# Feed-forward passes of a two-block model by one level of Strassen's scheme, with the down products as a second phase

### What does this kernel compute?

```python
def swiglu(h, w_in, w_out):
    g, u = jnp.split(h @ w_in, 2, axis=-1)
    return (jax.nn.silu(g) * u) @ w_out
...
        x = x + g2 * rmsnorm(swiglu(modulate(x, norm_g[l, 2], sh2, sc2), ffn_w_in[l], ffn_w_out[l]),
                             norm_g[l, 3])
        if need_ctx:
            ctx = ctx + cg1 * rmsnorm(y_ctx, norm_g[l, 1])
            ctx = ctx + cg2 * rmsnorm(swiglu(modulate(ctx, norm_g[l, 2], csh2, csc2), ffn_w_in[l],
                                             ffn_w_out[l]), norm_g[l, 3])
```

### What does the change do?

In slices 1 to 10 of each pass, the product of the two token tiles with the gate and up weights is one of 2 x 2 blocks (tokens by two tiles, inputs by two halves, outputs by gate and up), and is made from seven block products and sums of blocks (Strassen's scheme in Winograd's form) instead of eight products. Slice 0 stays as it was. VectorE makes the sums of the weight blocks (in SBUF, per slice) and of the activations (once per pass), and puts the products together out of PSUM. The turned activations of all 11 slices are kept, and the down products follow as a second phase: blocks are two token tiles by two halves of a slice by two halves of the output, and each of the seven products is added up over the 11 slices in a bank of its own. VectorE adds the banks to the output `ff_y` in SBUF, from which the update of the residual then reads it. Weights come in that order, first gate and up of all slices, then down. The first weights of the experts are fetched after the first half of the convolution's weights, once the third pass's update is done; before, their loads stood behind the last feed-forward weights in the queue. Several semaphores elsewhere are merged into one with other counts. Lines that are taken away in the feed-forward functions stand in the kernel above, and are left out here.

```diff
+        def ff_banks_of(i):
+            return 2 * (1 - i % 2), 2 * (1 - i % 2) + 1
+        FF_LAST_BANK = {"p6": 4, "p2": 5, "p5": 0, "p3": 1, "p7": 2, "p4": 3}
+        ff_filled = {}
+        FF_TAIL = 3
...
+                n.block += 2
+                for i in range(NFF):
+                    for s, at in zip(n.slots(2), (i * EH, i * EH + D_FF)):
+                        fill(s, columns(wi, at // EH, kmajor))
+                        ff_free[s] = (block_done, n.block) if i == 0 else (sem("ff_products"), ff_units_done(n.ff, i))
+                for j in range(NFF):
+                    (s,) = n.slots(1)
+                    fill(s, wo[j * EH:(j + 1) * EH, :].rearrange("(p j) n -> p (j n)", j=2))
+                    ff_free[s] = (sem("ff_products"), ff_down_done(n.ff, j))
+                n.ff += 1
...
             def first_experts_ahead():
-                sp.wait_ge(x_updated, 10)
+                sp.wait_ge(x_updated, 12)
                 experts_ahead(0)
             def experts(l, ahead=None):
@@ -697,12 +720,13 @@
             n.pos = OUT_AT
             stream([columns(I["attn_w_out"][0], j, pmajor) for j in range(4)], 2)
             ffn(1)
-            first_experts_ahead()
             w = I["conv_in_w_2"][0]
             for c in range(4):
                 for part in range(3):
                     stream([columns(w, 4 * part + c, kmajor)], 2)
+                if c == 1:
+                    first_experts_ahead()
...
+            def ff_product(out, lhsT, rhs, opens=False):
+                for k in range(KC // 2):
+                    m = pe.matmul(out, lhsT(k), rhs(k), start=opens and k == 0, stop=k + 1 == KC // 2, skip_group_check=True)
+                return m
+            def mlp(col0):
+                f, tp0, gu0 = n.ff, n.tp + 4, n.gu
+                strassen = FF_UNITS * f
                 assert gu0 % 2 == 0
...
+                def tile(t, k0):
+                    return lambda k: hT[:, k0 + k, col0 + t * P:col0 + (t + 1) * P]
+                def h_sum(q):
+                    return lambda k: ff_h_sums[:, q, k * P:(k + 1) * P]
+                def turn(i, bank):
+                    if i == 0:
+                        pe.wait_ge(gu_evacuated, gu0 + 2)
+                    else:
+                        pe.wait_ge(hid_done, strassen + i)
+                    pe.wait_ge(tp_evacuated, tp0 + i - 1)
                     for j in range(2):
                         for t in range(2):
+                            m = pe.transpose(ps[:, bank, j * EH + t * P:j * EH + (t + 1) * P], ff_hid[:, t, j::2], ident[:, :])
                     m.then_inc(tp_full, 1)
...
+                def turn_bank(i):
+                    return 6 + (tp0 + i) % 2
+                for i in range(1, NFF):
+                    m0 = strassen + i - 1
+                    g, u = n.slots(2)
+                    filled(g)
+                    filled(u)
+                    ff_filled[f, i] = [(slot_filled[s], 16 * used[s]) for s in (g, u)]
+                    x, y = ff_banks_of(i)
+                    x_lo, x_hi, y_lo, y_hi = (ps[:, b, EH * e:EH * (e + 1)] for b in (x, y) for e in range(2))
+                    def chunk(v, k0):
+                        return lambda k: v[:, (k0 + k) * EH:(k0 + k + 1) * EH]
+                    t1, t2, t4 = ff_weight_sums_of(i)
+                    gate_w, up_w = ring[:, g, :], ring[:, u, :]
+                    if i == 1:
                         pe.wait_ge(x_updated, n.x)
...
+                    if i >= 3:
+                        pe.wait_ge(sem("ff_c"), 2 * (strassen + i - 2))
+                    ff_product(x_lo, tile(0, 0), chunk(gate_w, 0), opens=True)
+                    if i == 1:
+                        pe.wait_ge(sem("ff_sums"), FF_SUMS * f + 1)
+                    pe.wait_ge(sem("ff_weights"), FF_WEIGHTS * f + 2 * i - 1)
+                    ff_product(x_hi, h_sum(1), chunk(t2, 0)).then_inc(products_done, 1)
+                    ff_product(y_lo, h_sum(0), chunk(t1, 0), opens=True)
+                    pe.wait_ge(sem("ff_weights"), FF_WEIGHTS * f + 2 * i)
+                    ff_product(y_hi, tile(1, KC // 2), chunk(t4, 0)).then_inc(products_done, 1)
+                    pe.wait_ge(sem("ff_u"), 2 * m0 + 1)
+                    ff_product(x_lo, tile(0, KC // 2), chunk(gate_w, KC // 2))
+                    turn(i - 1, turn_bank(i - 1))
+                    ff_product(x_hi, h_sum(2), chunk(up_w, 0)).then_inc(products_done, 1)
+                    pe.wait_ge(sem("ff_taken"), FF_TAKEN * f + 2 * i)
+                    ff_product(y_lo, h_sum(3), chunk(up_w, KC // 2)).then_inc(products_done, 1)
+                down_slots = n.slots(NFF)
+                bank_of = {"p1": 13 - turn_bank(NFF - 1), **FF_LAST_BANK}
+                def down_product(name, j):
+                    w = ring[:, down_slots[j], :]
+                    t1, t2, t4 = ff_down_sums_of(j)
+                    lhsT, rhs = {"p1": (ff_hidT[:, j, 0, 0:P], w[:, 0:512]),
+                                 "p2": (ff_hidT[:, j, 1, 0:P], w[:, 1024:1536]),
+                                 "p3": (ff_hid_sums[:, j, 3, :], w[:, 1536:2048]),
+                                 "p4": (ff_hidT[:, j, 1, P:2 * P], t4),
+                                 "p5": (ff_hid_sums[:, j, 0, :], t1),
+                                 "p6": (ff_hid_sums[:, j, 1, :], t2),
+                                 "p7": (ff_hid_sums[:, j, 2, :], w[:, 512:1024])}[name]
+                    return pe.matmul(ps[:, bank_of[name], :], lhsT, rhs, start=j == 0, stop=j + 1 == NFF, skip_group_check=True)
+                def down_ready(j):
+                    filled(down_slots[j])
+                    ff_filled[f, "down", j] = [(slot_filled[down_slots[j]], 16 * used[down_slots[j]])]
+                    pe.wait_ge(sem("ff_weights"), FF_WEIGHTS * f + 2 * FF_UNITS + j + 1)
+                    pe.wait_ge(sem("ff_sums"), FF_SUMS * f + 2 + j)
+                early, late = ("p6", "p2", "p5", "p3", "p1"), ("p7", "p4")
+                pe.wait_ge(sem("ff_c"), 2 * (strassen + FF_UNITS - 1))
+                pe.wait_ge(tp_evacuated, tp0 + NFF - 1)
+                for j in range(2):
+                    down_ready(j)
+                    for name in early:
+                        down_product(name, j)
+                turn(NFF - 1, turn_bank(NFF - 1))
+                for j in range(2):
+                    for name in late:
+                        m = down_product(name, j)
+                    m.then_inc(products_done, 1)
+                for j in range(2, NFF - FF_TAIL):
+                    down_ready(j)
+                    for name in early + late:
+                        m = down_product(name, j)
+                    m.then_inc(products_done, 1)
+                for j in range(NFF - FF_TAIL, NFF):
+                    down_ready(j)
+                for name in ("p1", "p6", "p2", "p5", "p3", "p7", "p4"):
+                    for j in range(NFF - FF_TAIL, NFF):
+                        m = down_product(name, j)
+                        if j + 1 == NFF or name == "p4":
+                            m.then_inc(products_done, 1)
+                pe.wait_ge(sem("ff_summed"), 2 * f + 1)
+                n.ff += 1
+                n.x += 2
...
+                def second_sigmoid(i):
+                    act.wait_ge(sem("ff_c"), 2 * (strassen + i) - 1)
+                    nc.scalar.activation(ff_sig[:, 1, :], ff_c21, ACT.Sigmoid).then_inc(sem("ff_sig"), 1)
                 for t in range(2):
+                    act.wait_ge(block_done, b0 + 1 + t)
+                    nc.scalar.activation(ff_sig[:, t, :], ps[:, 4 + t, 0:EH], ACT.Sigmoid).then_inc(sem("sig_ready"), 1)
+                for i in range(1, NFF):
+                    m0 = strassen + i - 1
+                    x, y = ff_banks_of(i)
+                    if i >= 2:
+                        second_sigmoid(i - 1)
+                    act.wait_ge(products_done, ff_units_done(f, i - 1) + 1)
+                    nc.scalar.copy(ff_p1, ps[:, x, 0:EH]).then_inc(sem("ff_taken"), 1)
+                    act.wait_ge(products_done, ff_units_done(f, i - 1) + 2)
+                    if i >= 2:
+                        act.wait_ge(sem("ff_hid"), m0)
+                    nc.scalar.copy(ff_p5, ps[:, y, 0:EH]).then_inc(sem("ff_taken"), 1)
+                    turned_back(i - 1)
+                    act.wait_ge(sem("ff_u"), 2 * m0 + 2)
+                    nc.scalar.activation(ff_sig[:, 0, :], ps[:, x, 0:EH], ACT.Sigmoid).then_inc(sem("ff_sig"), 1)
+                second_sigmoid(NFF - 1)
+                turned_back(NFF - 1)
+                n.ff += 1
+                n.block += 2
+                n.gu += 2
+                n.tp += NFF
+                tell.told["sig_ready"] = tell.told.get("sig_ready", 0) + 2
+                tell.told["tp_evacuated"] = n.tp
+                if ahead:
+                    nc.scalar.preload_act_table(ACT.Sqrt)
+                    for _ in ahead:
                         root_of_norm()
...
```

(211 more changed lines are left out.)

228 lines of the change are left out of this document (65 added, 163 removed).

### What does the profiler show before the change?

The page is one execution under the profiler, slowest core; times in us unless marked ns, Lnnn a source line. Parts: engine busy times, 40 slices in busy tenths (PEclk is TensorE's granted clock), DMA queues, the critical chain, the costliest instruction groups (busy, mean ns, idle before and its releaser), DMA issues.

```text
span 2882.4 us, 33862 instructions
## 1 busy us (share of the span) xinstructions
PE 2476.9 (86%) x13694; PEld 1325.9 (46%) x13694; DVE 815.2 (28%) x1716; ACT 446.2 (15%) x843; POOL 201.3 (7%) x265
## 2 busy tenths in 40 slices
PE   6998997999999997899989877667699988777676
PEld 4454555444444444444476433232287944323222
DVE  3155637410120045300034211111167652011111
ACT  1032222110010013200110200000123421000001
POOL 3122111200010010000020000000000010000000
PEclk9999999999999999999999998988899989889888
DMA  8576569254354442253654899999942258999997
GB/s 277 208 241 243 206 238 364 95 174 146 131 197 148 158 154 98 80 176 131 233 187 146 318 417 395 421 421 421 393 144 73 64 201 349 407 393 415 421 415 320
DMA packets 265449, 722.16 MB, mean 251 GB/s; under 512 B 15312, under 2 KB 149104, under 8 KB 211952
## 3 DMA queue, kind: packets, MB, share of 16 engines
q1 hardware_dynamic: 252352, 692.10, 63.4%
q0 software_dynamic: 12976, 28.31, 2.9%
HBM read 719.17 MB, written 1.18 MB: 250 GB/s over the span
## 4 chain that ended last, share of the span: by engine, by line
PE 63%; issue 16%; DMA 12%; DVE 6%; ACT 2%; SPq 1%; POOL 0%; DVEq 0%; ACTq 0%; POOLq 0%
PE ps L935 23%; DMA ring<-in_moe_w_up 8%; PE ps L1048 8%; PE ps L1567 5%; PE ps L960 5%; PE ps L1152 4%; PE ps L1134 3%; PE ps L1106 2%; DMA ring<-in_ada_w 2%; PE ps L1686 2%; PE ps L971 1%; SPq L576 1%; PE ps L1482 1%; PE ps L940 1%; ACT hT L1813 1%
## 5 line engine op out<-in xcount | busy, mean ns | idle before, releaser
L935 PE MATMUL ps<-ring,hT 128*128 128x512 f32 x1568 | 698.5, 600 | 16.3 <-ACT hT L1813 12.2
L935 PEld LDWEIGHTS ps<-ring,hT 128*128 128x128 f32 x1568 | 297.3, 193 | 371.4 <-issue 353.0
L1567 PE MATMUL ps<-arena 128*32 128x512 f32 x1536 | 280.8, 709 | 153.2 <-DMA ring<-in_moe_w_up 147.7
L1567 PE MATMUL ps<-ring,arena 128*32 128x512 f32 x512 | 280.0, 710 | 0.0
L1048 PE MATMUL ps<-ring,arena 128*128 128x512 f32 x528 | 232.2, 593 | 2.4 <-ACT arena L1903 2.4
L1567 PEld LDWEIGHTS ps<-arena 128*32 128x32 f32 x1536 | 69.8, 127 | 338.8 <-issue 201.7
L2423 DVE SCALAR_TENSOR_TENSOR arena<-ps,arena 128x256 f32<-128x256 f32 x66 | 28.1, 425 | 579.1 <-ACT arena L1899 578.8
L960 PE MATMUL ps<-hT,ring 128*128 128x256 f32 x768 | 171.2, 385 | 2.5 <-ACT hT L1813 1.5
L1048 PEld LDWEIGHTS ps<-ring,arena 128*128 128x128 f32 x528 | 100.1, 190 | 127.7 <-issue 127.7
L960 PEld LDWEIGHTS ps<-hT,ring 128*128 128x128 f32 x768 | 147.5, 193 | 24.0 <-ACT hT L1813 2.3
L1594 PE MATMUL ps<-ring,arena 128*32 128x512 f32 x1024 | 126.3, 636 | 23.6 <-ACT arena L2205 23.6
(11 more groups left out here) (511 smaller groups left out, 2408.6 us busy)
## 6 DMA issues: line engine op xcount, KB each, us to landing
ring<-in_moe_w_down SPq DMA_DIRECT2D x128, 1024.0 KB, 15.7
ring<-in_ada_w SPq DMA_DIRECT2D x48, 2048.0 KB, 12.4
arena<-in_moe_w_gate SPq DMA_DIRECT2D x96, 1024.0 KB, 11.3
arena<-in_moe_w_up SPq DMA_DIRECT2D x96, 1024.0 KB, 9.6
ring<-in_ffn_w_in SPq DMA_DIRECT2D x66, 1024.0 KB, 9.3
ring<-in_ffn_w_out SPq DMA_DIRECT2D x33, 1024.0 KB, 4.9
ring<-in_moe_w_gate SPq DMA_DIRECT2D x32, 1024.0 KB, 15.7
ring<-in_moe_w_up SPq DMA_DIRECT2D x32, 1024.0 KB, 17.8
```

The source lines that it names most:

```text
L935: m = pe.matmul(o3, lhsT_of(k), ring[:, a:a + 2, k * EH:(k + 1) * EH], start=start and k == 0, stop=stop and k == KC - 1)
L1567: m = pe.matmul(ps[a * CAP:(a + 1) * CAP, 6, :].rearrange("p (u c) -> p u c", u=2), x_slots[:, k, a * CAP:(a + 1) * CAP], slot_pair(gate_s ...
```

### How fast was the old version?

| | |
|---|---|
| time, median of 3 | 2892.72 us (2888.23 to 2896.65) |
| span of the profiled execution | 2882.4 us |
| TensorE busy | 2476.9 us (86%) |
| VectorE busy | 815.2 us (28%) |
| ScalarE busy | 446.2 us (15%) |
| read from HBM | 719.17 MB |

### Did it help?

New time over old: 0.9762, so faster.

The changed kernel takes 2822.13 us (median of 4, 2818.49 to 2825.53) beside 2892.51 us of the kernel before: 0.9762 of it, 95% interval 0.9747 to 0.9777. It is faster by 70 us, in the range, near its lower end. The profiled execution has a span of 2818.7 us, for 2882.4 before.

A forecast was written before the change was run, and what follows sets the result against it. TensorE was taken to bound the feed-forward passes. From 2892.7 us, 77 us of products left out were subtracted and 18 us of exposed work added, giving 2834 us, range 2812 to 2868.

The forecast's parts named there:

- the products left out save 49 + 28 us: Feed-forward passes: seven products for eight save 49 us in 30 gate-and-up units and 28 us in 33 down slices.
- VectorE fits with a microsecond of slack at the first partial sum: Gate-and-up units: VectorE's added 10 us per unit run beside 12.6 us of TensorE, with about a microsecond of slack.
- the strongest case against: Shared banks: VectorE's additions run in series with TensorE, a unit takes 15.3 us, 81 us over 30 units, about 2915 us.
- exposed remain about 18 us: Feed-forward passes: some 4 us per pass and a few tenths of a microsecond of handshakes per unit stay exposed.
- The later fetch of the experts' weights: Convolution: the experts' weights are fetched later, during it, at no expected cost.

### Why was the prediction right, and where its sum was off?

**The main cause.** TensorE set the pace of the feed-forward passes before, and sets it still: the gain is the seven block products in place of eight. The passes are 77 us shorter in the profile (26.9, 26.8 and 23.2 us). Putting zeros through TensorE in place of the missing product gives the time back. With it put back in the gate-and-up products alone the kernel took 2871.84 us instead of 2822.13, and the passes were 50 us longer. With it put back in the down products alone the passes were 28 us longer; the kernel took 2837.39 us, only 15 us more, since the stretches behind the passes were 14 us shorter in that run. In the passes the two make 78 us, so the new order by itself is worth about nothing there. This is a sum of two runs; none put both back.

**The forecast that the products left out save 49 + 28 us: right.** A unit (gate and up of one slice for both tiles, with one turn) takes 12.55 us (28 quarter-products, matmuls of 256 columns, of 0.432 us and a turn of 0.46 us) for 14.20, in 30 units 49 us; a down slice takes 6.01 us for 6.87, in 33 slices 28 us.

**The forecast that VectorE fits with a microsecond of slack at the first partial sum: right.** The first partial sum, which VectorE takes out of the bank that TensorE fills further, is done 1.06 us before TensorE needs that bank. With one sum of 1024 columns made three times over, 2.5 us more per unit, TensorE waited 1.41 us at that place in each of nine units a pass, the unit grew to 14.17 us, and the kernel took 2867.64 us. So the strongest case against, in which VectorE's additions fall in series with TensorE and a unit takes 15.3 us, did not come true but was near: those 2.5 us took back 45 of the 70 us.

**The term that was mis-sized: "exposed remain about 18 us".** The prediction added 4 us per pass for sums, the start of the down phase and the last additions, and a few tenths of a microsecond per unit for handshakes at semaphores. In the first two passes nothing is exposed. TensorE's only waits are the four of 0.9 us for the first turned tiles that it had before, and the step from the last unit into the down phase has no gap. The handshakes cost nothing here: the units are as long as their products and their turn, and I had charged each handshake. A wait of 0.8 us for the last turned slice also vanished in each of these two passes. Only the end of the third pass shows a cost, in TensorE's wait for the updated residual, 9.23 us for 7.20 (the profile names no releaser for the longer one; VectorE wrote the tile until 1372.75, and TensorE began at 1372.86). VectorE's timeline at that place, with TensorE's first row behind it, in the changed kernel and in the kernel before:

```profile
1363.73 0.69 DVE L2608 TENSOR_TENSOR arena<-ps,arena 128x512 f32<-128x512 f32 x1 [1.16 <-PE ps L1129]
...
1364.65 1.28 DVE L2442 SCALAR_TENSOR_TENSOR arena<-arena,ys,v_gate 128x1024 f32<-128x1024 f32 x1
...
1372.86 1.94 PE L995 MATMUL ps<-ident,h 128*128 128x128 f32 x8 [9.23 <-issue]
```

```profile
1440.72 1.29 DVE L2373 SCALAR_TENSOR_TENSOR ps<-ps,ys,v_gate 128x1024 f32<-128x1024 f32 x1
...
1449.58 1.97 PE L971 MATMUL ps<-ident,h 128*128 128x128 f32 x8 [7.20 <-DVE h L2407]
```

Before, VectorE began the first tile's update at 1440.7, under the last down products, which ended at about 1442.4. Now it first finishes the last addition of the second tile, 0.8 us after the products' end, and begins the first tile's update behind it. So the term came to 2 us in place of 18. This is read from the timeline; no run took it away. The other 1.7 us by which the third pass gained less in the first profile are one block at its start (1153.78) of 8.83 us instead of 7.13, with a granted clock of 0.98 over the pass. In a second measurement of the same kernel (2816.4 us, called the repeat) that block took 7.13 us, and the pass 220.36.

**The later fetch of the experts' weights, which the prediction put at no cost: no wait for it shows, but the stretches behind the passes grew.** The loads are issued from 1370.00, and the first expert product runs at 1536.13, after a wait of 0.83 us for ScalarE's copy and none for a load. Still, of the 77 us in the passes 70 reached the time (74 in the repeat). The stretches behind the passes (the convolution with the first experts, and all that follows), whose products the change leaves alone, were 13 us longer in the first profile and 8 us in the repeat. TensorE's waits there for the experts' weights, and its stalls with no wait behind them (total, times, longest), in the changed kernel and in the kernel before:

```profile
PE ps L1641 <- DMA ring<-in_moe_w_up: 146.3, 27, 7.0
PE ps L1629 <- issue: 15.1, 7, 3.3
```

```profile
PE ps L1567 <- DMA ring<-in_moe_w_up: 147.7, 26, 6.9
PE ps L1555 <- issue: 13.3, 5, 3.5
```

Neither explains 13 us. What grew is TensorE's busy time on the same products: 512.56 and 642.73 us for 499.72 and 638.69, 17 us together, at a granted clock of 0.90 and 0.91 for 0.92 in both; its idle time fell by 4 us. The clock alone does not order the runs: at 0.91 and 0.92 these stretches took 1431.6 us with the down product put back, and 1440.6 us with the sum made three times over. I blamed stalls of TensorE of some 2.7 us that no wait explains. Putting 33 matmuls of one column into TensorE's program ahead of these stretches moved the stalls and left the time (1442.4 us, in the slowest of six executions). Over all profiles these stretches took 1432.8 us in the kernel before, 1445.8 and 1441.0 in the changed kernel, and 1431.6 to 1442.4 in its four edited forms. The kernel before itself took 2881.88 to 2904.27 us from execution to execution, so a difference of 8 to 13 us between single profiles can be chance, and of the kernel before there is one profile only. What sets the clock there, and whether the later fetch or the semaphores that were merged have a part in it, was not tried.

**How near the forecast came is in part luck.** The 18 us that it added were almost absent, and the 7 us of the passes' gain that did not reach the time were in no term of it. Without either the sum would have been 2892.5 - 77 = 2815.5 us (an estimate), still in the range of 2812 to 2868, but by little.

### What carries over to other kernels?

Where TensorE is busy for 99% of a stretch at full clock and VectorE stands idle for most of it, one level of Strassen's scheme is worth its eighth of the products, if the sums of the operands can run a unit ahead. Price VectorE's part by the chain to the place where TensorE needs its result and by the slack there, not by its busy time and not by a fee per semaphore: here 2.5 us more per unit left VectorE less busy than TensorE, and still cost 45 us. When the profile's stages can be cut at the same events in both kernels, check the forecast stage by stage: the total here also held 8 to 13 us from stages whose products the change did not touch.

### What did the runs show of the hardware?

A stall of TensorE, released by no semaphore, lies at a place that goes with the length of its program: after the 17th of 32 records of the first products that gather tokens for the experts in both profiles of the changed kernel (2.71 and 2.85 us), and not there with 33 short matmuls ahead. The Trainium skill's page "Runtime: NRT & Kernel Launch", section "Instruction fetch mechanics", says that engines stream their instructions in blocks by DMA, mostly hidden, and that a taken branch breaks the sequence. This place agrees with that; that the fetch is what stalls here was not shown.

TensorE's 27 waits for expert weights in the changed kernel, 2.2 to 7.1 us each, have the low clock (1.2 GHz) behind them. The products at 1599.13, after a wait of 5.16 us, begin with a row of three records of 1.07 us. Such a row takes 0.63 us at full clock (2.4 GHz), as at 1533.71 of a second profile of that kernel, where the granted clock was 1.00. Behind 24 of the waits the first row is already slow; behind the other three the second is: at 1629.14, after a wait of 2.81 us, the first row takes 0.63 us and the next 1.02 us.

```profile
1599.13 1.07 PE L1641 MATMUL ps<-arena 128*32 128x512 f32 x3 [5.16 <-DMA ring<-in_moe_w_up]
```

The Trainium skill's page "TensorE: Matmul & The Clock Gate", section "HAM oscillation — how this bites in real kernels", describes this repeated fall of the clock behind DMA waits, and the row at 1599.13 agrees with it. In the first two feed-forward passes, where TensorE's longest wait is 0.9 us, the granted clock stays at 1.00. In the third, two blocks that follow a wait of the same length did not run alike: behind 1.94 us in the first profile the block took 8.83 us, at a granted clock of about 0.8, and behind 1.93 us in the second profile 7.13 us, at 1.00.
